# Routing weights at eviction, and a token's two expert rows added on GpSimd

**Profiler page.** How to read it: one execution, slowest core, us unless ns; L and a number is a source line. 1 busy time by engine, 2 the same in 40 slices (tenths; PEclk the granted TensorE clock), 3 DMA queues, 4 the chain that set the end, 5 groups by cost and what they waited for, 6 DMA issues and landing times. The chain is left out here.

```text
span 1341.8 us, 20134 instructions
## 1 busy us (share of the span) xinstructions
PE 1214.3 (90%) x7349; PEld 579.7 (43%) x7349; DVE 737.5 (55%) x1712; ACT 302.8 (23%) x674; POOL 340.4 (25%) x523
## 2 busy tenths in 40 slices
PE   4888999999999998998983389999999999999956
PEld 1653444444445666444542343344333334343422
DVE  0253887889716563689888624334344343433319
ACT  0433455542137665200110000000000000000015
POOL 0213755556940000233222011111111111111103
PEclk8899999999989999999996589999999999999978
DMA  9821222222202203534321999999999999999985
GB/s 360 304 69 38 75 74 82 87 73 71 71 13 75 80 5 104 168 123 139 97 67 60 403 404 417 413 397 378 391 418 417 415 417 416 415 415 414 414 336 212
DMA packets 94049, 312.88 MB, mean 233 GB/s; under 512 B 18832, under 2 KB 39516, under 8 KB 73436
## 3 DMA queue, kind: packets, MB, share of 16 engines
q1 hardware_dynamic: 84540, 277.11, 53.5%
q10 hardware_dynamic: 2304, 16.78, 3.7%
q0 software_dynamic: 7104, 17.67, 3.4%
HBM read 290.30 MB, written 27.42 MB: 237 GB/s over the span
## 5 line engine op out<-in xcount | busy, mean ns | idle before, releaser
L2000 PE MATMUL psum<-wgu,xgT 128*32 128x256 f32 (+1 forms) x2592 | 322.6, 470 | 1.7 <-DVE xgT L2222 1.4
L709 PE MATMUL psum<-w_sb,mixT 128*128 128x512 f32 x512 | 227.0, 596 | 0.0
L2000 PEld LDWEIGHTS psum<-wgu,xgT 128*32 128x32 f32 (+1 forms) x2592 | 123.4, 122 | 193.3 <-issue 154.4
L2010 PE MATMUL psum<-wd,hidT 128*32 128x256 f32 (+1 forms) x1296 | 166.3, 469 | 0.9 <-DMA wd<-in_w_down_dram 0.9
L2277 DVE TENSOR_TENSOR hid<-silu,psum 128x256 f32<-128x256 f32 (+1 forms) x57 | 20.8, 365 | 256.9 <-ACT silu L2191 256.9
L709 PEld LDWEIGHTS psum<-w_sb,mixT 128*128 128x128 f32 x512 | 94.7, 190 | 120.6 <-issue 107.9
L2075 POOL DMA_INDIRECT ys_dram<-yy,rowidx x57 | 56.4, 990 | 326.7 <-DVE yy L2245 318.3
L2191 ACT ACTIVATE silu<-psum 128x256 f32<-128x256 f32 (+1 forms) x57 | 19.3, 338 | 492.7 <-PE psum L2000 492.7
L1519 PE MATMUL psum<-w_o,mixT 128*128 128x512 f32 x256 | 116.1, 608 | 1.1 <-PEq L1194 1.1
L1011 DVE TENSOR_SCALAR_CACHE_REDUCE above<-bias,cand 128x384 int8<-128x384 f32 (+3 forms) x128 | 108.3, 846 | 4.6
L2010 PEld LDWEIGHTS psum<-wd,hidT 128*32 128x32 f32 (+1 forms) x1296 | 59.1, 121 | 90.3 <-issue 73.0
(11 more groups left out here) (399 smaller groups left out, 1521.8 us busy)
## 6 DMA issues: line engine op xcount, KB each, us to landing
wgu<-in_w_gate_dram SPq DMA_DIRECT2D x64, 1024.0 KB, 20.7
wgu<-in_w_up_dram SPq DMA_DIRECT2D x64, 1024.0 KB, 23.4
wd<-in_w_down_dram SPq DMA_DIRECT2D x64, 1024.0 KB, 19.9
ada_b<-in_w_ada_dram ACTq DMA_DIRECT2D x16, 1024.0 KB, 4.9
ada_a<-in_w_ada_dram SPq DMA_DIRECT2D x4, 2048.0 KB, 16.1
w_sb<-in_w_in_dram SPq DMA_DIRECT2D x4, 2048.0 KB, 10.0
y<-ys_dram SPq DMA_DIRECT2D x8, 1024.0 KB, 7.1
x_nat<-in_x_prompt_dram SPq DMA_DIRECT2D x8, 512.0 KB, 5.3
```

What stands on the lines that cost most here:

```text
L709: last = nc.tensor.matmul(bank[2 + n % 2], mixT[:, k, t * P:(t + 1) * P], w_sb[:, k, n0:n0 + 512], start=(k == 0), stop=(k == DC - 1))
L2000: last = nc.tensor.matmul(out[m * j:m * j + m, 0:8 * m], xT[:, k, at:at + m], cols[:, j, :, :, :], start=(k == 0), stop=(k == DC - 1))
L2010: last = nc.tensor.matmul(out[m * j:m * j + m, 0:w], hidT[:, t, k, 0:m], wd[b][:, k, w * j:w * j + w], start=(k == 0), stop=(k == KD - 1))
```

**Old kernel.**

| what | value |
|---|---|
| time, median of 3 runs (range) | 1344.74 us (1342.92 to 1344.97) |
| span of the profiled execution | 1341.8 us |
| PE busy | 1214.3 us, 90% |
| VectorE (DVE) busy | 737.5 us, 55% |
| ScalarE (ACT) busy | 302.8 us, 23% |
| GpSimd (POOL) busy | 340.4 us, 25% |
| HBM over the span | 237 GB/s |

**Task.**

```python
def hier_moe(x, w_group_router, w_expert_router, w_gate, w_up, w_down):
    ...
    wts = (g_w * top_p / jnp.sum(top_p, axis=-1, keepdims=True)).reshape(-1)
    ...
    xs = x[tok_s]
    hid = jax.nn.silu(lax.ragged_dot(xs, w_gate, sizes)) * lax.ragged_dot(xs, w_up, sizes)
    ys = lax.ragged_dot(hid, w_down, sizes) * wts[order][:, None].astype(x.dtype)
    return jax.ops.segment_sum(ys, tok_s, num_segments=N)

# in decoder_layer
    f = hier_moe(h.reshape(B * T, D), w_group_router, w_expert_router, w_gate, w_up, w_down).reshape(B, T, D)
    x = layer_norm(DEEPNORM_ALPHA * x + gate2 * f, ln2_g, ln2_b)
```

**Change tried.** The routing weights are computed in the routing block, where a second chain of 18 matmuls carries them into the order of the expert rows. The two per-row coefficients of the eviction are multiplied by the weight once. In the closing loop the diagonal matmuls are gone: VectorE adds the two rows of the first tile, GpSimd those of the other eight, in SBUF. The first two gathers are issued at the end of the routing block instead of the start of the next. The buffers of the gathered rows and of the last layer norm's vectors have places of their own, and these vectors are loaded during the expert stage.

```diff
@@ the routing block, VectorE
+                    dve.wait_ge(e_exp, 2)
+                    then(v.tensor_reduce(gsum[:, :], gs[:, :, :], AX, ALU.add))
...
+                    then(v.tensor_tensor(weight[:, 1, :], weight[:, 0, :], ex[:, :], ALU.mult))
+                    v.tensor_scalar(weight[:, :, TILES], weight[:, :, TILES], c("valid")[:, TILES:TILES + 1], None, ALU.mult).then_inc(e_wt, 1)
...
+                    dve.wait_ge(e_wlist, 1)
+                    then(v.tensor_copy(wlists[:, :], bank[1][:, 0:NCOL]))
@@ the routing block, GpSimd
+                    pool.wait_ge(e_wt, 1)
+                    pool.wait_ge(e_is, 1)
+                    nc.gpsimd.tensor_tensor(oneweight[:, :, :].rearrange("p (k t) n -> p k t n", k=2), ismine[:, :, :].rearrange("p (k t) n -> p k t n", k=2),
+                                            weight[:, :, :].unsqueeze(3).to_broadcast([P, 2, TA, NCOL]), ALU.mult).then_inc(e_oneweight, 1)
                     pool.wait_ge(e_lane, len(KINDS))
+                    pool.wait_ge(e_tok, 1)
+                    gather(0, 0, f_x[0])
+                    gather(1, 1, f_x[1])
@@ the routing block, TensorE
+                    pe.wait_ge(e_oneweight, 1)
+                    for n in range(2 * TA):
+                        last = nc.tensor.matmul(bank[1][:, 0:NCOL], onepos[:, n, :], oneweight[:, n, :], start=(n == 0), stop=(n == 2 * TA - 1))
+                    last.then_inc(e_wlist, 1)
@@ the expert stage
-                    gather(0, 0, f_x[0])
-                    gather(1, 1, f_x[1])
...
+                                last = nc.tensor.matmul(bank[6][:, q * NCOL:(q + 1) * NCOL], lanes[:, q, :], wlists[:, :], start=True, stop=True)
...
+                        then(v.tensor_tensor(prompt_row[:, :, :], prompt_row[:, :, :], row_weight, ALU.mult))
+                        then(v.tensor_tensor(sample_row[:, :, :], sample_row[:, :, :], row_weight, ALU.mult))
@@ the closing loop, SyncE
-                            sp.wait_ge(g_f, t + 1)
+                            sp.wait_ge(g_res, t + 1)
                             load_rows(sp, t + 4)
@@ the closing loop, GpSimd
+                    for t in range(TA + 1):
+                        if 1 <= t < TA:
+                            r = rows(t)
+                            pool.wait_ge(g_y[t % 4], 16 * (t // 4 + 1))
+                            g.tensor_tensor(y12[0:r, t % 4, 0, :], y12[0:r, t % 4, 0, :], y12[0:r, t % 4, 1, :], ALU.add).then_inc(g_f, 1)
+                        if t >= 1:
+                            r, m = rows(t - 1), rstd[0:rows(t - 1), (t - 1) % 3, :]
+                            pool.wait_ge(g_sq, t)
+                            g.tensor_scalar(m, m, 1.0 / D, EPS, ALU.mult, ALU.add).then_inc(g_eps, 1)
+                            pool.wait_ge(g_eps, t)
+                            g.tensor_tensor(m, m, c("minushalf", r)[:, 0:1], ALU.pow).then_inc(g_rs, 1)
@@ the closing loop, TensorE
-                        for k in range(2):
-                            for half in range(2):
-                                last = nc.tensor.matmul(bank[2 * (t % 4) + half][0:r, :], diag[0:r, k, t, 0:r], y12[0:r, t % 4, k, half * 512:(half + 1) * 512],
-                                                        start=(k == 0), stop=(k == 1))
-                        last.then_inc(g_f, 1)
@@ the closing loop, VectorE
+                    dve.wait_ge(g_y[0], 16)
+                    v.tensor_tensor(y12[:, 0, 0, :], y12[:, 0, 0, :], y12[:, 0, 1, :], ALU.add).then_inc(g_first, 1)
+                    dve.wait_ge(g_first, 1)
                     for t in range(TA + 2):
...
-                            dve.wait_ge(g_f, t + 1)
-                            f = psum[0:r, 1024 * (t % 4):1024 * (t % 4) + 1024]
+                            if t >= 1:
+                                dve.wait_ge(g_f, t)
+                            f = y12[0:r, t % 4, 0, :]
```

More of the change, by code:

```diff
@@ L1344, in step_kernel @@
             ei = at_route("ei", 3808, [P, 2, TA])
-            gsum, gw, pw = (at_route(n, 3904 + 64 * i, [P, TA]) for i, n in enumerate(("gsum", "gw", "pw")))
             ohg, gpri, el, pri = (at_route(n, 4096 + 32 * i, [P, EPG]) for i, n in enumerate(("ohg", "gpri", "el", "pri")))
@@ L1709, in step_kernel @@
         exi = sb(keep, "exi", [1, NE + MAXEXTRA + 1], I32)
-        diag = sb(keep, "diag", [P, 2, TILES + 1, P])
-        g_diag = sem(keep, "g_diag")
+        wlists = sb(keep, "wlists", [P, NCOL])
+        xg = sb(keep, "xg", [P, 2, D])
+        f_x = [sem(keep, f"f_x{i}") for i in range(2)]
         g_gv = sem(keep, "g_gv")
@@ L1719, in step_kernel @@
         f_gate = sem(keep, "f_gate")
+        vec2 = {n: sb(keep, "v2" + n, [P, D]) for n in ("ln2_g", "ln2_b")}
         weights = keep.enter_context(ExitStack())
@@ L1728, in step_kernel @@
         wd = [sb(weights, f"wd{i}", [P, DE // P, D]) for i in range(3)]
-        vec2 = {n: nc.alloc_sbuf_tensor_at("v2" + n, [P, D], F32, offset=y_at + 4 * (i + 16) * KB) for i, n in enumerate(("ln2_g", "ln2_b"))}
+        wd2_at = nc.sbuf_base - 16 * KB
         gate2_s = nc.alloc_sbuf_tensor_at("gate2_s", [NS, D], F32, offset=y_at + 72 * KB)
@@ L1744, in load_rows, with gather @@
             sp.dma_start(y12[0:rows(t), t % 4, :, :], src).then_inc(g_y[t % 4], 16)
+        def gather(b, at, done):
+            nc.gpsimd.indirect_dma_start(out=xg[:, b, :], out_offset=None, in_=h2_dram[:, :],
+                                         in_offset=bass.IndirectOffsetOnAxis(ap=tokens[:, at:at + 1].bitcast(U32), axis=0),
+                                         bounds_check=TOK - 1, oob_is_err=False).then_inc(done, 16)
         def load_gate_up(sp, owner, b, h, done):
@@ L1776, in step_kernel @@
             onetile = sb(ctx, "onetile", [P, 2 * TA, NCOL])
+            ismine = nc.alloc_sbuf_tensor_at("ismine", [P, 2 * TA, NCOL], F32, offset=wd2_at)
+            oneweight = nc.alloc_sbuf_tensor_at("oneweight", [P, 2 * TA, NCOL], F32, offset=wd2_at + 4 * KB)
+            gsum, gw, pw = (sb(ctx, n, [P, TA]) for n in ("gsum", "gw", "pw"))
             below = sb(ctx, "below", [1, MAXEXTRA, NE])
@@ L1795, in step_kernel @@
             e_list = sem(ctx, "e_list")
+            e_wt = sem(ctx, "e_wt")
+            e_is = sem(ctx, "e_is")
+            e_tok = sem(ctx, "e_tok")
+            e_oneweight = sem(ctx, "e_oneweight")
+            e_wlist = sem(ctx, "e_wlist")
             e_lane = sem(ctx, "e_lane")
@@ L1843, in _ @@
                     v.tensor_scalar(isrank[:, :], bank[5][0:NE, 0:NE], c("token", NE)[:, 0:1], None, ALU.is_equal).then_inc(e_isr, 1)
+                    dve.wait_ge(e_exp, 2)
+                    then(v.tensor_reduce(gsum[:, :], gs[:, :, :], AX, ALU.add))
+                    then(v.reciprocal(gw[:, :], gsum[:, :]))
+                    then(v.tensor_scalar(pw[:, :], ex[:, :], 1.0, None, ALU.add))
+                    then(v.reciprocal(pw[:, :], pw[:, :]))
+                    then(v.tensor_tensor(weight[:, 0, :], gw[:, :], pw[:, :], ALU.mult))
+                    then(v.tensor_tensor(weight[:, 1, :], weight[:, 0, :], ex[:, :], ALU.mult))
+                    v.tensor_scalar(weight[:, :, TILES], weight[:, :, TILES], c("valid")[:, TILES:TILES + 1], None, ALU.mult).then_inc(e_wt, 1)
                     dve.wait_ge(e_pre, 1)
@@ L1867, in _ @@
                     places = onetile[:, :, :].rearrange("p (k t) n -> p k t n", k=2)
-                    then(v.tensor_tensor(places, bc(c("iota")[:, 0:NCOL].unsqueeze(1).unsqueeze(1), P, 2, TA, NCOL),
-                                         bc(row_f[:, :, :].unsqueeze(3), P, 2, TA, NCOL), ALU.is_equal))
-                    v.tensor_tensor(places, places, bc(tokoff[:, :, :].unsqueeze(3), P, 2, TA, NCOL), ALU.mult).then_inc(e_tile, 1)
+                    held = ismine[:, :, :].rearrange("p (k t) n -> p k t n", k=2)
+                    v.tensor_tensor(held, bc(c("iota")[:, 0:NCOL].unsqueeze(1).unsqueeze(1), P, 2, TA, NCOL),
+                                    bc(row_f[:, :, :].unsqueeze(3), P, 2, TA, NCOL), ALU.is_equal).then_inc(e_is, 1)
+                    dve.wait_ge(e_is, 1)
+                    v.tensor_tensor(places, held, bc(tokoff[:, :, :].unsqueeze(3), P, 2, TA, NCOL), ALU.mult).then_inc(e_tile, 1)
                     for k in range(2):
@@ L1885, in _ @@
                     then(v.tensor_scalar(tokens[:, 0:2], listi[:, 0:2], 1, 2047, ALU.logical_shift_right, ALU.bitwise_and))
-                    then(v.tensor_scalar(tokens[:, 2:NCOL], listi[:, 2:NCOL], 1, None, ALU.logical_shift_right))
+                    v.tensor_scalar(tokens[:, 2:NCOL], listi[:, 2:NCOL], 1, None, ALU.logical_shift_right).then_inc(e_tok, 1)
                     then(v.tensor_copy(lists[:, :], bank[4][:, 0:NCOL]))
+                    dve.wait_ge(e_wlist, 1)
+                    then(v.tensor_copy(wlists[:, :], bank[1][:, 0:NCOL]))
                 @block.gpsimd
@@ L1931, in step_kernel @@
             turn_at = {min(i for i in range(N) if block_of[i] == b - 1): b for b in range(1, NB)}
```

(16 more changed lines are left out.)

**Predicted.** The closing loop was to decide: VectorE sets its pace, and GpSimd's additions come on top. 24 us more there, less 5 for the early start and 2 from routing, about 16 us slower: 1360 us, range 1349 to 1368.

**Effect.** Slower: a run takes 1.0% more time than it did.

The changed kernel takes 1356.19 us (median of 4 runs, 1355.76 to 1356.27); the kernel before, run beside it, 1343.83 us. The ratio is 1.010, with a 95% interval of 1.0084 to 1.0116: 12.4 us slower. The span of the profiled execution grew from 1341.8 to 1354.3 us, by 12.5 us.

The account below looks back on a forecast made before the run.

Parts of the forecast that it names:

- Main cause: Closing loop: GpSimd's additions and VectorE's instructions, all reading SBUF alone after the change, shut each other out; 24 us more over seven tiles.
- The cost of a tile: Closing loop: a tile costs about 3.6 + 2.35 + 0.9 = 6.9 us instead of 3.5.
- The early start: Closing loop: the first tiles no longer wait for TensorE's sum, which gives 4 to 5 us back.
- Routing: Routing block: the second matmul chain ends it 4 to 8 us later, gathers are issued earlier; net gain 2 us.
- the expert stage was to keep its length: Expert stage: no operation added per piece, so it keeps its length but starts elsewhere.
- the block's end would follow the weight chain: Routing block: weights pass through a second chain of 18 matmuls (first chain 7.87 us), so it ends 4 to 8 us later.
- the loop's term: Closing loop: the dearer tiles add 24 us over seven tiles, before the early start is taken off.

**Why the prediction was right, and which of its terms were off.**

The prediction said slower, at 1360 us within 1349 to 1368; measured were 1356.19 us, 12.4 us more than the 1343.83 us of the kernel before.

**Main cause: right.** In the traces 8.7 of the 12.5 us lie in the closing loop and 3.8 in routing and experts. The prediction held that GpSimd's additions and VectorE's instructions with two SBUF inputs shut each other out, so that the closing loop pays for both. With the closing sum alone put back on TensorE the kernel took 1345.05 us, 11.1 us less; the traces put 9.4 us of that into the closing loop. With GpSimd additions that nobody reads put beside that sum, it took 1356.36 us: 11.3 us more without any wait for them (9.8 of it in the loop's trace), and a VectorE instruction of 1.27 us shown with 2.77 us. In the changed kernel a tile takes 5.86 us instead of 3.53, that is 2.33 us more, GpSimd's addition of 2.35 us in full. With the additions moved a tile ahead in GpSimd's queue, so that VectorE no longer waited for a sum, a tile still took 5.62 us (the kernel 1351.10 us): the order in the queue is worth 0.24 us a tile.

The trace before had told both halves: a VectorE instruction on 4 columns took 2.38 us beside a GpSimd addition of 2.35 us, and a GpSimd operation on one column 4.32 us beside four VectorE instructions. The new kernel also took away the one residual instruction that read PSUM. The Trainium skill's SBUF — State Buffer, SBUF: two separate sides, has the pair of ports that the two engines share as an exclusive lock, held for a whole instruction; the trace agrees, as the instruction of 2.77 us ended 1.08 us after the addition.

**The cost of a tile: mis-sized.** The prediction had 3.6 + 2.35 + 0.9 = 6.9 us, or 24 us over seven tiles. The 0.9 us of GpSimd's two one-column operations had no row behind it and does not come on top: they took 1.29 and 1.41 us beside VectorE's instructions, which stayed at 1.22 and 1.28 us. A tile costs 5.86 us, and six tiles go at that pace (1306.63 to 1341.77), which makes 14.0 us more. With 0.8 at the loop's ends, it is 14.8 us longer from the first residual to the end, not 24.

**The early start: a little small.** 4 to 5 us were forecast; the first residual starts 6.1 us earlier after the first load of rows (7.13 us instead of 13.23).

**Routing: the sign was wrong.** A net gain of 2 us was forecast, because gathers (indirect loads of token rows) issued earlier would let TensorE start earlier, and the expert stage was to keep its length. Measured by stages, routing and experts became 3.8 us longer (0.3 and 3.4 us, rounded). TensorE's first transpose did not move (774.51 instead of 774.61). The step that failed is that the block's end would follow the weight chain, 4 to 8 us later than before: it came 11 us later (774.3 instead of 763.1) and follows the landing of the gathers that are now in the block. The next block started 1.0 us after the second gather had landed (773.3), 4.6 us after the weight chain was copied out. When SyncE also loaded the third expert's weights inside the block, the second gather landed at 775.6 and the next block's start moved with it to 776.8, though the chain was copied out at 768.2; that kernel took 1358.95 us. Meanwhile nobody asked for weights in the changed kernel, and the DMA engines rested for most of 6 us: TensorE waited 2.6 us more for gate and up weights in a stage where it had waited 0.2 us for them, and 0.4 us less for down weights. With seven more matmuls ahead of it, the second piece started 1.26 us later. These three add up to 3.5 us, but no run shows what the later request alone is worth: with the third expert's weights asked for in time, the waits fell by 1.7 us, but the first piece's matmuls took 1.6 us longer (6.60 us instead of 4.97) as TensorE's granted clock rose later, and the expert stage got no shorter. That the early gathers alone, without the weight chain, would hold the block as long was not tried. With the sum back on TensorE and all of the routing change left in, the kernel was 0.1 to 3.0 us slower than the kernel before, with a loop 0.7 us shorter.

The sum in the prediction's own terms: 14.8 - 6.1 + 3.8 = 12.5 us instead of 24 - 5 - 2, which is 17 (the prediction wrote about 16). That the total came within 4 us is in part luck: the loop's term was 9.2 us too large, and routing, which cost 3.8 us instead of giving 2, made up for more than half of that.

**What to carry to other kernels.**

An addition moved to GpSimd is no gift to VectorE when both read SBUF twice: here 2.33 of an addition's 2.35 us came out of the loop that VectorE bounds, and 1.5 to 1.8 us still did where nobody waited for the result and one VectorE instruction of three read PSUM. An input left in PSUM keeps a VectorE instruction out of that quarrel (1.21 us beside a running addition). And a transfer issued early inside a block does not help if the block's end waits for it to land: look at what stands behind that end, here the request for the next weights.

**What was not expected of the hardware.**

GpSimd's one-column operations were treated differently in two places. In the kernel before, one took 4.32 us and ended only when VectorE stopped after four instructions in a row; in the changed loop the same operation got in behind a single VectorE instruction (1.29 us), with the next VectorE instruction at its usual 1.22 us. What decides this stays open. The addition itself took 2.35 us where VectorE's took 1.23 us on the same shape, a ratio of 1.9; the Trainium skill's GPSIMD Engine Reference, Engine selection, gives about twice for two inputs, and the trace agrees.
